# A hybrid decoder layer on eight cores: rsqrt on ScalarE, a PSUM bank of its own for transposes, and a planner with one DMA line per queue

## The chip, the cores and the metric

The kernel runs on one Trainium2 chip, on 8 cores, and each core takes one of the 8 sequences of the batch. Nothing is exchanged between cores. The time is that of the device for the slowest core, in microseconds (us). A core has TensorE (matmuls, in the profile PE, its weight loads PEld), VectorE (DVE), ScalarE (ACT), GpSimd (POOL) and SyncE (SP, which here only issues DMAs).

## The reference

```python
xn = rms_norm(x, ln_g)                                  # x: (8, 4096, 1024) float32
b_gate, c_gate, x_conv, g_conv, x_lru, g_lru = split(xn @ w_in)   # six of 1024 columns
y_conv = b_gate * conv3(c_gate * x_conv)                # causal, depthwise
y_conv = headwise_rms_norm(y_conv, 8, conv_out_g) * silu(g_conv)
u = conv4(x_lru) + lru_conv_b
r, i = sigmoid(u @ w_a + b_a), sigmoid(u @ w_i + b_i)   # 16 blocks of 64x64
a = exp(8 * r * log_sigmoid(lam))
h_t = a_t * h_{t-1} + sqrt(1 - a_t^2) * (i_t * u_t)     # along the sequence
y_lru = headwise_rms_norm(h, 16, lru_out_g) * silu(g_lru)
out = rms_norm(x + concat(y_conv, y_lru) @ w_out, final_g)
```

rms_norm multiplies by rsqrt(mean(x^2) + 1e-6) over the 1024 features of a position.

## The kernel before

**Tiling.** The 4096 positions of a core are cut into 8 chunks (n) of 512, and the columns of w_in into 8 groups (j). A group holds 128 columns of each of the six parts, so it needs 6 projections of 8 matmuls (`proj`, L430). `conv_chunk` makes 128 channels of the convolution branch and `lru_chunk` 128 of the recurrent one, with channels on the partitions and 512 positions along. The results go to yT. When all 16 parts of yT of a chunk are there, `out_tile` does the output projection for 128 positions at a time: two halves of 512 columns with 16 matmuls each (L586), each followed by VectorE's addition of x (L591), and then the final norm. `in_tile` loads 128 positions of x, norms them, transposes them with 8 TensorE transposes (L403) into a PSUM bank and copies them to xnT (L407).

**Norms of positions.** ScalarE squares and sums (L388, L595), VectorE scales and adds eps (L390, L597), GpSimd raises one number per partition to the power -0.5 (L393, L600), and VectorE multiplies (L395, L602). There are 32 input and 32 output tiles, so 64 such steps. The head-wise norms inside the chunks use ScalarE's Ln and Exp on whole tiles (L481 and L483, L561 and L563). ScalarE's functions lie in tables: Ln and Exp are marked "E" in the program, Tanh and Silu "B", and between them stands an ACT_TABLE_LOAD.

**PSUM.** Eight banks: 0 to 3 for the projections in turn, 4 for the gates and the convolution's norm sums, 5 for the recurrent branch's norm sums and the transposes, 6 and 7 for the two halves of an output tile in turn.

**Weights.** A group's weights (1.5 MB in bf16) go to one of three buffers wbuf. The first time they come from w_in_r in float32 through GpSimd's queue, which converts them (`load_group`, L299). In chunk 0 groups 0 and 1 are also stored to a bf16 scratch copy wsc over SP's queue, groups 2 to 4 in chunk 1 and groups 5 to 7 in chunk 2; later loads read this copy over SP's queue. A load into a buffer waits until TensorE has used its old contents and, where there is a store from it, until the store has landed. w_out comes in eight pieces through GpSimd's queue, listed in chunk 1 without any dependence on earlier work.

**What sets the order.** The program lists operations with what they read and write and a planned duration. `Prog.schedule` is a list scheduler: at each step it takes the operation that can start first by its own clock, the lowest index among equals (on ScalarE an operation of the table that is not loaded counts 1 us later). This gives each engine, and each DMA-issuing queue with it, a fixed order. On the chip an engine follows its order and waits at semaphores. The planned times are not used otherwise. A planned DMA starts when the one before it in the planner's line has ended, takes its bytes at 220 GB/s, and is there 2 us later:

```python
            if o.kind == "dma":
                t0 = max(st + o.dur, dma_free)
                dma_free = t0 + o.lat
                o.fin = t0 + o.lat + 2.0
```

Of the kernel before, what the change touches and what calls it, by code (L numbers as in the profile page):

```python
# [9 lines left out]
F32 = mybir.dt.float32  # L10
BF16 = mybir.dt.bfloat16
AF = mybir.ActivationFunctionType
ALU = mybir.AluOpType

ENGS = ("pe", "act", "dve", "pool", "sp")
# [13 lines left out]
class Prog:  # L29
# [35 lines left out]
    def schedule(self, sync_lat=0.15):  # L65
        ops = self.ops
        n = len(ops)
        succ = [[] for _ in range(n)]
        npred = [0] * n
        for o in ops:  # L70
            npred[o.idx] = len(o.deps)
            for d in o.deps:
                succ[d].append(o.idx)
        eng_free = {e: 0.0 for e in ENGS}
        avail = {e: {} for e in ENGS}
        dma_free = 0.0
        for o in ops:
            o.fin = None
            if npred[o.idx] == 0:
                avail[o.eng][o.idx] = 0.0  # L80
        order = {e: [] for e in ENGS}
        done = 0
        cur_tbl = None
        self.nswitch = 0
        while done < n:
            best = None
            for e in ENGS:
                a = avail[e]
                if not a:
                    continue  # L90
                ef = eng_free[e]
                if e == "act":
                    c = min((max(rt, ef) + (TBL_PEN if (ops[i].tbl is not None and ops[i].tbl != cur_tbl) else 0.0), i)
                            for i, rt in a.items())
                else:
                    c = min((max(rt, ef), i) for i, rt in a.items())
                if best is None or c < best[0]:
                    best = (c, e)
            (st, idx), e = best
            del avail[e][idx]  # L100
            o = ops[idx]
            if e == "act" and o.tbl is not None and o.tbl != cur_tbl:
                st = st - TBL_PEN + 1.3
                cur_tbl = o.tbl
                self.nswitch += 1
            o.start = st
            eng_free[e] = st + o.dur
            if o.kind == "dma":
                t0 = max(st + o.dur, dma_free)
                dma_free = t0 + o.lat  # L110
                o.fin = t0 + o.lat + 2.0
            else:
                o.fin = st + o.dur
            order[e].append(idx)
            done += 1
            for s in succ[idx]:
                npred[s] -= 1
                if npred[s] == 0:
                    so = ops[s]
                    rt = 0.0  # L120
                    for d in so.deps:
                        rt = max(rt, ops[d].fin + sync_lat)
                    avail[so.eng][s] = rt
        self.order = order
        self.makespan = max(o.fin for o in ops)
        self.busy = {e: sum(ops[i].dur for i in order[e]) for e in ENGS}
        return order
# [66 lines left out]
TC = 512  # L194
# [6 lines left out]
SPLIT = (2, 5)  # L201
WOUT_N = 1
NPJ = 4
BANKS = {"gr": 4, "gi": 4, "cs": 4, "ls": 5, "tr": 5}
OPB = (6, 7)
LN_HALF = math.log(0.5)

T_MM = 0.245
# [8 lines left out]
T_TINY = 0.15  # L217


def build_program(NT=8, taps=False):  # L220
    S = NT * TC
    NTT = S // 128
    nc = bass.Bass("TRN2", target_bir_lowering=False)
# [16 lines left out]
    es = ExitStack()  # L240
# [4 lines left out]
    idb = sb("idb", [128, 128], BF16)  # L245
# [12 lines left out]
    mhalf = sb("mhalf", [128, 1], F32)  # L258
# [13 lines left out]
    HC = sb("HC", [128, 8, 2], F32)  # L272
    HL = sb("HL", [128, 8, 4], F32)
    HS = sb("HS", [128, 8], F32)
    ps = es.enter_context(nc.psum_tensor("ps", [128, 8, TC], F32))
    bank = [ps[:, b, :] for b in range(8)]
    bank_bf = [ps[:, b, :].bitcast(BF16) for b in range(8)]

    sems = {e: es.enter_context(nc.semaphore("s_" + e)) for e in ("pe", "act", "dve", "pool")}
    dsems = {}  # L280
# [6 lines left out]
    P = Prog()  # L287
# [90 lines left out]
    def in_tile(g):  # L378
        n, tt = divmod(g, 4)
        ns = n % 2  # L380
        if g == 3:
            XB, rX, kX = xr[1], "xr1", "xrl1"
        else:
            s = (g if g < 3 else g - 1) % NXIN
            XB, rX, kX = xin[s], "xin%d" % s, "xin%d" % s
        dma("sp", XB[:], x_d[g * 128:(g + 1) * 128, :], [], [rX], kX, 524288)
        s2 = g % 2
        P.add("act", lambda h: h.activation(out=junk[:], in_=XB[:], func=AF.Square, accum_out=st_i[s2][:, 0:1]),  # L388
              reads=[rX], writes=["junk", "sti%d" % s2], dur=1.15)
        P.add("dve", lambda h: h.tensor_scalar(out=st_i[s2][:, 1:2], in0=st_i[s2][:, 0:1], scalar1=1.0 / D,  # L390
                                               scalar2=EPS, op0=ALU.mult, op1=ALU.add),
              reads=["sti%d" % s2], writes=["sti%db" % s2], dur=T_TINY)
        P.add("pool", lambda h: h.tensor_tensor(out=st_i[s2][:, 2:3], in0=st_i[s2][:, 1:2], in1=mhalf[:], op=ALU.pow),  # L393
              reads=["sti%db" % s2, "mhalf"], writes=["sti%dc" % s2], dur=T_TINY)
        P.add("dve", lambda h: h.scalar_tensor_tensor(out=xn[s2][:], in0=XB[:], scalar=st_i[s2][:, 2:3], in1=lng[:],  # L395
                                                      op0=ALU.mult, op1=ALU.mult),
              reads=[rX, "sti%dc" % s2, "lng"], writes=["xn%d" % s2], dur=1.25)
        ax = BANKS["tr"]

        def emit_T(h):  # L400
            last = None
            for k in range(NK):
                last = h.transpose(out=bank_bf[ax][:, k * 128:(k + 1) * 128], in_=xn[s2][:, k * 128:(k + 1) * 128],  # L403
                                   identity=idb[:])
            return last
        P.add("pe", emit_T, reads=["xn%d" % s2, "idb"], writes=["ps%d" % ax], dur=0.9)
        P.add("dve", lambda h: h.tensor_copy(out=xnT[ns][:, :, tt * 128:(tt + 1) * 128],  # L407
                                             in_=bank_bf[ax].rearrange("p (k t) -> p k t", t=128)),
              reads=["ps%d" % ax], writes=["xnT%d.%d" % (ns, tt)], dur=0.75)

    axc = [0]
    pjc = [0]
# [161 lines left out]
    def out_tile(g):  # L574
        n, tt = divmod(g, 4)
        s = g % 2
        ys = n % 2
        dma("sp", xr[s][:], x_d[g * 128:(g + 1) * 128, :], [], ["xr%d" % s], "xrl%d" % s, 524288)
        for half in range(2):
            b = OPB[opc[0] % len(OPB)]  # L580
            opc[0] += 1

            def emit(h, b=b, half=half):
                last = None
                for c in range(16):
                    last = h.matmul(bank[b], lhsT=yT[ys][:, c, tt * 128:(tt + 1) * 128],  # L586
                                    rhs=wout[:, c, half * 512:(half + 1) * 512], start=(c == 0), stop=(c == 15))
                return last
            P.add("pe", emit, reads=["yT%d.%d" % (ys, c) for c in range(16)] + WOUTR, writes=["ps%d" % b],
                  dur=16 * T_MM)  # L590
            P.add("dve", (lambda h, b=b, half=half: h.tensor_tensor(out=xr[s][:, half * 512:(half + 1) * 512],  # L591
                                                                    in0=bank[b], in1=xr[s][:, half * 512:(half + 1) * 512],
                                                                    op=ALU.add)),
                  reads=["ps%d" % b, "xr%d" % s], writes=["xr%d" % s], dur=T_DVE_PS)
        P.add("act", lambda h: h.activation(out=junk[:], in_=xr[s][:], func=AF.Square, accum_out=st_o[s][:, 0:1]),  # L595
              reads=["xr%d" % s], writes=["junk", "sto%d" % s], dur=1.15)
        P.add("dve", lambda h: h.tensor_scalar(out=st_o[s][:, 1:2], in0=st_o[s][:, 0:1], scalar1=1.0 / D,  # L597
                                               scalar2=EPS, op0=ALU.mult, op1=ALU.add),
              reads=["sto%d" % s], writes=["sto%db" % s], dur=T_TINY)
        P.add("pool", lambda h: h.tensor_tensor(out=st_o[s][:, 2:3], in0=st_o[s][:, 1:2], in1=mhalf[:], op=ALU.pow),  # L600
              reads=["sto%db" % s, "mhalf"], writes=["sto%dc" % s], dur=T_TINY)
        P.add("dve", lambda h: h.scalar_tensor_tensor(out=xr[s][:], in0=xr[s][:], scalar=st_o[s][:, 2:3], in1=fgb[:],  # L602
                                                      op0=ALU.mult, op1=ALU.mult),
              reads=["xr%d" % s, "sto%dc" % s, "fgb"], writes=["xr%d" % s], dur=1.25)
        dma("sp", out_d[g * 128:(g + 1) * 128, :], xr[s][:], ["xr%d" % s], [], "st%d" % s, 524288, final=True)
# [83 lines left out]
```

How the kernel before makes its waits and increments, by code:

```python
    def emit(self, handles, sems, get_dma_sem):  # L129
# [33 lines left out]
                        sem = get_dma_sem(p.dma_key)  # L163
                    else:
                        if p.eng == "pe" and e == "pe" and o.kind != "dma":
                            continue
                        key = ("e", p.eng)
                        sem = sems[p.eng]
                    if need.get(key, (None, 0))[1] < p.count:
                        need[key] = (sem, p.count)
                for key, (sem, val) in need.items():
                    if waited.get(key, 0) < val:
                        h.wait_ge(sem, val)
                        waited[key] = val
                        nwait += 1
                inst = o.emit(h)
# [1 line left out]
                    if o.kind == "dma":  # L178
                        inst.then_inc(get_dma_sem(o.dma_key), 16)
                    else:
                        inst.then_inc(sems[e], 1)
        h = handles["sp"]
        fin = {}
        for i in self.final_dma:
            o = ops[i]
            fin[o.dma_key] = max(fin.get(o.dma_key, 0), o.count)
        for k, v in fin.items():
            h.wait_ge(get_dma_sem(k), v)
        self.nwait = nwait
```

## Time and profile before

| | |
|---|---|
| median of 3 runs | 1226.18 us (1225.93 to 1230.74) |
| profiled execution | 1225.9 us |
| its span, slowest core (core 2) | 1224.9 us |
| spans of the other cores | 1216.9 to 1223.8 us |
| TensorE busy | 1006.4 us (82%) |
| ScalarE busy | 901.3 us (74%) |
| VectorE busy | 854.6 us (70%) |
| GpSimd busy | 515.8 us (42%) |

The profile is of one execution on its slowest core. Busy time is the sum of an engine's instructions; matmuls overlap each other, so TensorE's busy time says more than its work. "Idle before" is the time that the engine stood still before an instruction, and the name behind the arrow is what ended the wait.

### The profile page before, as it was taken

To read this page: it belongs to the slowest core of one execution; us is meant where nothing else is said; L and a number is where in the kernel's file an instruction comes from. 1 tells how busy PE (TensorE), PEld (TensorE's weight loads), DVE (VectorE), ACT (ScalarE), POOL (GpSimd) and SP (SyncE) were. 2 spreads that over 40 slices of the span, in tenths; PEclk is the share of its full clock that TensorE was granted. 3 is DMA by queue.
4 is the path that set the end of the run, shared out by engine and by line. 5 is a ranking of instruction groups with operands and counts; after the bars stand their busy time and mean duration, and the time that the engine had idled before them with its cause. 6 is when DMAs were issued, how large, how long until landed. Compare 5 with 4: busy or idle time off the path is not lost.

```text
span 1224.9 us, 16558 instructions; the slowest of 8 cores (1216.9 to 1224.9 us)
## 1 busy us (share of the span) xinstructions
PE 1006.4 (82%) x4616; PEld 441.6 (36%) x4616; DVE 854.6 (70%) x1123; ACT 901.3 (74%) x1284; POOL 515.8 (42%) x681
## 2 busy tenths in 40 slices
PE   0661789888987998889998899888988988899927
PEld 0320333333433443333343343333434433344403
DVE  1473388886778677787787777877777777778823
ACT  1484478788786777878788788878878787788841
POOL 3233145554446344444444434444444434355420
PEclk9995899999999999999999999999999999999959
DMA  9996846965353963443234322443233233332012
GB/s 195 201 220 121 167 109 161 191 148 155 132 195 55 253 199 118 150 172 138 99 159 171 128 104 115 155 172 128 104 147 138 87 123 131 126 138 87 35 35 103
DMA packets 28438, 170.36 MB, mean 139 GB/s; under 512 B 5422, under 2 KB 5550, under 8 KB 19132
## 3 DMA queue, kind: packets, MB, share of 16 engines
q1 hardware_dynamic: 22636, 138.12, 30.9%
q0 software_dynamic: 5712, 31.20, 15.4%
q8 instruction: 38, 0.62, 0.2%
q14 instruction: 52, 0.43, 0.1%
HBM read 171.14 MB, written 29.36 MB: 164 GB/s over the span
## 4 chain that ended last, share of the span: by engine, by line
PE 27%; DVE 23%; ACT 19%; issue 19%; POOL 7%; DMA 3%; DVEq 1%; ACTq 0%; SPq 0%; POOLq 0%
PE ps L430 18%; PE ps L586 6%; DVE l L516 6%; DVE l L551 5%; POOL l L548 3%; DMA xin<-x 2%; DVE l L565 2%; DVE l L512 2%; POOL yT L568 1%; ACT l L535 1%; ACT L535 1%; ACT l L502 1%; DVE cB L474 1%; DMA wbuf<-w_in_r 1%; ACT l L563 1%
## 5 line engine op out<-in xcount | busy, mean ns | idle before, releaser
L430 PE MATMUL ps<-xnT,wbuf 128*128 128x512 bf16 x3072 | 711.8, 385 | 20.2 <-DMA wbuf<-w_in_r 11.2
L430 PEld LDWEIGHTS ps<-xnT,wbuf 128*128 128x128 bf16 x3072 | 302.5, 99 | 381.1 <-issue 47.9
L586 PE MATMUL ps<-wout,yT 128*128 128x512 bf16 x1024 | 232.4, 382 | 5.7 <-POOL yT L568 4.9
L516 DVE SCALAR_TENSOR_TENSOR l<-l,PAR 128x512 f32<-128x512 f32 x192 | 171.4, 893 | 17.8 <-DVE l L516 0.5
L586 PEld LDWEIGHTS ps<-wout,yT 128*128 128x128 bf16 x1024 | 100.6, 98 | 126.7 <-issue 10.9
L537 POOL TENSOR_TENSOR l<-l 128x512 f32<-128x512 f32 x64 | 70.4, 1100 | 160.3 <-ACT l L535 160.2
L548 POOL TENSOR_TENSOR l<-l 128x512 f32<-128x512 f32 x64 | 88.8, 1388 | 111.5 <-DVE l L545 75.8
L568 POOL TENSOR_TENSOR yT<-l 128x512 bf16<-128x512 f32 x64 | 87.3, 1364 | 86.6 <-DVE l L565 76.4
L551 DVE TENSOR_TENSOR_SCAN l<-l,HS 128x512 f32<-128x512 f32 x64 | 88.0, 1375 | 50.9 <-POOL l L548 50.9
L557 ACT ACTIVATE lH<-l 128x512 bf16<-128x512 f32 x64 | 40.3, 629 | 101.9 <-DVE l L551 96.5
L489 POOL TENSOR_TENSOR yT<-cB,cSG 128x512 bf16<-128x512 f32 x64 | 90.0, 1406 | 57.4 <-DVE cB L486 34.1
L565 DVE SCALAR_TENSOR_TENSOR l<-l,PAR 128x512 f32<-128x512 f32 x64 | 52.8, 825 | 39.6 <-ACT l L563 39.4
L477 ACT ACTIVATE cY<-cB 128x512 bf16<-128x512 f32 x64 | 40.1, 626 | 49.8 <-DVE cB L474 49.7
L559 PE MATMUL ps<-lH,blk 128*128 128x512 bf16 x64 | 26.1, 408 | 53.5 <-ACT lH L557 50.7
L512 DVE TENSOR_SCALAR l<-l,PAR 128x512 f32<-128x512 f32 x64 | 39.1, 612 | 42.2 <-ACT l L502 42.1
L465 DVE SCALAR_TENSOR_TENSOR cB<-cA,PAR,cB 128x512 f32<-128x512 f32 x64 | 64.0, 1000 | 5.9 <-DVE cB L463 0.6
L453 DVE TENSOR_TENSOR cA<-ps,cB 128x512 f32<-128x512 f32 x64 | 43.7, 683 | 30.2 <-PE ps L430 23.3
L403 PE MATMUL ps<-idb,xn 128*128 128x128 bf16 x256 | 22.3, 238 | 51.4 <-DVE xn L395 43.0
L591 DVE TENSOR_TENSOR xr<-ps,xr 128x512 f32<-128x512 f32 x64 | 43.7, 683 | 26.6 <-PE ps L586 26.2
L524 PE MATMUL ps<-lUB,gw 128*128 128x512 bf16 x64 | 24.5, 383 | 44.0 <-DVE lUB L522 38.6
L445 ACT ACTIVATE cB<-ps 128x512 f32<-128x512 f32 x64 | 37.6, 587 | 30.0 <-PE ps L430 30.0
L602 DVE SCALAR_TENSOR_TENSOR xr<-xr,sto,fgb 128x1024 f32<-128x1024 f32 x32 | 41.9, 1310 | 24.5 <-POOL sto L600 24.5
(75 smaller groups left out, 1476.9 us busy)
## 6 DMA issues: line engine op xcount, KB each, us to landing
wbuf<-wsc SPq DMA_DIRECT2D x47, 1536.0 KB, 6.8
wbuf<-w_in_r POOLq DMA_DIRECT2D x17, 1536.0 KB, 15.4
xr<-x SPq DMA_DIRECT2D x33, 512.0 KB, 5.5
out<-xr SPq DMA_DIRECT2D x32, 512.0 KB, 2.7
xin<-x SPq DMA_DIRECT2D x31, 512.0 KB, 7.7
wsc<-wbuf SPq DMA_DIRECT2D x8, 1536.0 KB, 9.5
wout<-w_out_r POOLq DMA_DIRECT2D x8, 512.0 KB, 52.9
lng<-ln_g SPq DMA_DIRECT2D x1, 512.0 KB, 13.8
```

The source lines that it names most:

```text
L430: last = h.matmul(bank[b], lhsT=wbuf[wslot][:, k, col0:col0 + 128], rhs=xnT[ns][:, k, :], start=(k == 0), stop=(k == NK - 1))
L453: P.add("dve", lambda h: h.tensor_tensor(out=A[:, 2:TC + 2], in0=bank[b_c], in1=Bt[:], op=ALU.mult), reads=["ps%d" % b_c, rB], writes=[rA] ...
L465: P.add("dve", lambda h: h.scalar_tensor_tensor(out=Bt[:], in0=A[:, 1:TC + 1], scalar=pw(1), in1=Bt[:], op0=ALU.mult, op1=ALU.add), reads= ...
L489: P.add("pool", lambda h: h.tensor_tensor(out=yT[ys][:, j, :], in0=Bt[:], in1=SG[:], op=ALU.mult), reads=[rB, rSG], writes=["yT%d.%d" % (y ...
L512: P.add("dve", lambda h: h.tensor_scalar(out=T2[:], in0=T1[:, 3:TC + 3], scalar1=pw(6), scalar2=pw(7), op0=ALU.mult, op1=ALU.add), reads=[ ...
L516: P.add(eng, (lambda h, k=k: h.scalar_tensor_tensor(out=T2[:], in0=T1[:, 3 - k:TC + 3 - k], scalar=pw(6 - k), in1=T2[:], op0=ALU.mult, op1 ...
L537: P.add("pool", lambda h: h.tensor_tensor(out=T1[:, 0:TC], in0=T3[:], in1=T3[:], op=ALU.mult), reads=[r3], writes=[r1, r1h], dur=T_POOL_TT)
L548: P.add("pool", lambda h: h.tensor_tensor(out=T4[:], in0=T4[:], in1=T1[:, 0:TC], op=ALU.mult), reads=[r4, r1, r1h], writes=[r4], dur=T_POO ...
L551: P.add("dve", lambda h: h.tensor_tensor_scan(out=T2[:], data0=T3[:], data1=T4[:], initial=HS[:, j:j + 1], op0=ALU.mult, op1=ALU.add), rea ...
L565: P.add("dve", lambda h: h.scalar_tensor_tensor(out=T2[:], in0=T2[:], scalar=pw(12), in1=T4[:], op0=ALU.mult, op1=ALU.mult), reads=[r2, r4 ...
L568: P.add("pool", lambda h: h.tensor_tensor(out=yT[ys][:, 8 + j, :], in0=T2[:], in1=T5[:], op=ALU.mult), reads=[r2, r5], writes=["yT%d.%d" % ...
L586: last = h.matmul(bank[b], lhsT=yT[ys][:, c, tt * 128:(tt + 1) * 128], rhs=wout[:, c, half * 512:(half + 1) * 512], start=(c == 0), stop=( ...
```

## The change

Three edits. The planner keeps the time at which the DMA line is free for each issuing queue and no longer one for all. The power of -0.5 on GpSimd becomes Ln and then Exp with scale -0.5 on ScalarE, marked "E", in `in_tile` and in `out_tile`. The transposes get a PSUM tensor of their own in bf16 (psT, 2 KB per partition, which is one bank), the float32 tensor shrinks to seven banks, and the output projection uses bank 6 for both halves.

```diff
-        dma_free = 0.0
+        dma_free = {e: 0.0 for e in ENGS}
...
-                t0 = max(st + o.dur, dma_free)
-                dma_free = t0 + o.lat
+                t0 = max(st + o.dur, dma_free[e])
+                dma_free[e] = t0 + o.lat
...
-BANKS = {"gr": 4, "gi": 4, "cs": 4, "ls": 5, "tr": 5}
-OPB = (6, 7)
+BANKS = {"gr": 4, "gi": 4, "cs": 4, "ls": 5}
+OPB = (6,)
...
-    ps = es.enter_context(nc.psum_tensor("ps", [128, 8, TC], F32))
-    bank = [ps[:, b, :] for b in range(8)]
-    bank_bf = [ps[:, b, :].bitcast(BF16) for b in range(8)]
+    ps = es.enter_context(nc.psum_tensor("ps", [128, 7, TC], F32))
+    psT = es.enter_context(nc.psum_tensor("psT", [128, 2 * TC], BF16))
+    bank = [ps[:, b, :] for b in range(7)]
...
-        P.add("pool", lambda h: h.tensor_tensor(out=st_i[s2][:, 2:3], in0=st_i[s2][:, 1:2], in1=mhalf[:], op=ALU.pow),
-              reads=["sti%db" % s2, "mhalf"], writes=["sti%dc" % s2], dur=T_TINY)
+        P.add("act", lambda h: h.activation(out=st_i[s2][:, 3:4], in_=st_i[s2][:, 1:2], func=AF.Ln), tbl="E",
+              reads=["sti%db" % s2], writes=["sti%dd" % s2], dur=0.25)
+        P.add("act", lambda h: h.activation(out=st_i[s2][:, 2:3], in_=st_i[s2][:, 3:4], func=AF.Exp, scale=-0.5), tbl="E",
+              reads=["sti%dd" % s2], writes=["sti%dc" % s2], dur=0.25)
...
-                last = h.transpose(out=bank_bf[ax][:, k * 128:(k + 1) * 128], in_=xn[s2][:, k * 128:(k + 1) * 128],
+                last = h.transpose(out=psT[:, k * 128:(k + 1) * 128], in_=xn[s2][:, k * 128:(k + 1) * 128],
...
-        P.add("pe", emit_T, reads=["xn%d" % s2, "idb"], writes=["ps%d" % ax], dur=0.9)
+        P.add("pe", emit_T, reads=["xn%d" % s2, "idb"], writes=["psT"], dur=0.9)
...
-                                             in_=bank_bf[ax].rearrange("p (k t) -> p k t", t=128)),
-              reads=["ps%d" % ax], writes=["xnT%d.%d" % (ns, tt)], dur=0.75)
+                                             in_=psT[:].rearrange("p (k t) -> p k t", t=128)),
+              reads=["psT"], writes=["xnT%d.%d" % (ns, tt)], dur=0.75)
```

`out_tile` has the same replacement of its power with st_o in place of st_i.

## Rows read from the trace of the kernel before

**Rows 1.** The page, busy time, share of the span and instructions of each engine.
```profile
PE 1006.4 (82%) x4616; PEld 441.6 (36%) x4616; DVE 854.6 (70%) x1123; ACT 901.3 (74%) x1284; POOL 515.8 (42%) x681
```
**Rows 2.** Busy time in two stretches; the columns are in the first line.
```profile
core 2: us, PE busy (x) PEld busy (x) DVE busy (x) ACT busy (x) POOL busy (x), PEclk, DMA share, GB/s
103.00:118.00 15.00, 2.56 (x17) 1.65 (x17) 5.50 (x7) 5.28 (x9) 4.37 (x8) 0.50 0.29 75
712.50:851.80 139.30, 125.69 (x578) 54.92 (x577) 106.19 (x141) 112.39 (x160) 60.36 (x81) 0.98 0.37 136
```
**Rows 3.** Timeline of PE and DVE around two output tiles.
```profile
650.70 0.38 PE L559 MATMUL ps<-lH,blk 128*128 128x512 bf16 x1
653.27 0.68 DVE L591 TENSOR_TENSOR xr<-ps,xr 128x512 f32<-128x512 f32 x1
...
713.14 3.62 PE L586 MATMUL ps<-wout,yT 128*128 128x512 bf16 x16
718.26 0.69 DVE L591 TENSOR_TENSOR xr<-ps,xr 128x512 f32<-128x512 f32 x1
```
**Rows 4.** The chain that ended last, by engine.
```profile
PE 27%; DVE 23%; ACT 19%; issue 19%; POOL 7%; DMA 3%; DVEq 1%; ACTq 0%; SPq 0%; POOLq 0%
```
**Rows 5.** Timelines of SP, PE and POOL, start: start us, us, instruction.
```profile
36.46 10.57 SPq L299 DMA_DIRECT2D wsc<-wbuf  x2
...
82.69 0.61 PE L403 MATMUL ps<-idb,xn 128*128 128x128 bf16 x8
83.47 0.62 POOL L299 DMA_DIRECT2D wbuf<-w_in_r  x1 [1.02 <-PE ps L403]
...
113.67 1.15 POOL L299 DMA_DIRECT2D wbuf<-w_in_r  x2
...
129.25 1.01 PE L430 MATMUL ps<-xnT,wbuf 128*128 128x512 bf16 x2 [11.20 <-DMA wbuf<-w_in_r]
```
**Rows 6.** The chain that ended last, in order of time, tail.
```profile
1187.29 30.46 PE ps L586 x128
...
1217.84 0.70 DVE xr L591
...
1220.18 0.56 POOL sto L600
```
**Rows 7.** Landing times: wsc from 36.46, from 46.7; wout from 35.5; wbuf from 113.67; xin.
```profile
DMA to landing us min/median/max: 40.5/40.5/40.5
DMA to landing us min/median/max: 36.1/36.1/36.1
DMA to landing us min/median/max: 60.4/61.6/62.8
DMA to landing us min/median/max: 15.4/20.7/26.0
DMA to landing us min/median/max: 18.7/25.9/28.6
```
**Rows 8.** Timeline around 36 us.
```profile
35.77 0.68 DVE L407 COPY xnT<-ps 128x1024 bf16<-128x1024 bf16 x1
...
36.60 1.01 PE L403 MATMUL ps<-idb,xn 128*128 128x128 bf16 x8 [1.81 <-DVE xnT L407]
```
**Rows 9.** Groups by line: count, busy us, mean ns, idle before and its releasers.
```profile
L393 POOL TENSOR_TENSOR sti<-sti,mhalf 128x1 f32<-128x1 f32 x32 | 25.1, 786 | 43.7 <-DVE sti L390 43.7
L600 POOL TENSOR_TENSOR sto<-sto,mhalf 128x1 f32<-128x1 f32 x32 | 18.0, 562 | 57.2 <-DVE sto L597 57.2
L403 PE MATMUL ps<-idb,xn 128*128 128x128 bf16 x256 | 22.3, 238 | 51.4 <-DVE xn L395 43.0 <-ACT l L561 4.9 <-DVE xnT L407 1.8
L526 ACT ACT_TABLE_LOAD x40 | 51.3, 1283 | 1.9 <-PE ps L524 1.2
```
**Rows 10.** Timeline of ACT, the first instructions.
```profile
7.01 1.28 ACT L334 ACT_TABLE_LOAD   x1 [7.01 <-DVE PAR L331]
8.31 0.22 ACT L334 ACTIVATE PAR<-PAR 128x8 f32<-128x8 f32 x1
8.67 0.31 ACT L336 ACTIVATE PAR<-PAR,oneb 128x8 f32<-128x8 f32 x1
```

More of the change, by code:

```diff
@@ L397, in in_tile @@
               reads=[rX, "sti%dc" % s2, "lng"], writes=["xn%d" % s2], dur=1.25)
-        ax = BANKS["tr"]
         def emit_T(h):
@@ L599, in out_tile @@
               reads=["sto%d" % s], writes=["sto%db" % s], dur=T_TINY)
-        P.add("pool", lambda h: h.tensor_tensor(out=st_o[s][:, 2:3], in0=st_o[s][:, 1:2], in1=mhalf[:], op=ALU.pow),
-              reads=["sto%db" % s, "mhalf"], writes=["sto%dc" % s], dur=T_TINY)
+        P.add("act", lambda h: h.activation(out=st_o[s][:, 3:4], in_=st_o[s][:, 1:2], func=AF.Ln), tbl="E",
+              reads=["sto%db" % s], writes=["sto%dd" % s], dur=0.25)
+        P.add("act", lambda h: h.activation(out=st_o[s][:, 2:3], in_=st_o[s][:, 3:4], func=AF.Exp, scale=-0.5), tbl="E",
+              reads=["sto%dd" % s], writes=["sto%dc" % s], dur=0.25)
         P.add("dve", lambda h: h.scalar_tensor_tensor(out=xr[s][:], in0=xr[s][:], scalar=st_o[s][:, 2:3], in1=fgb[:],
```

## The prediction

> **What bounds the kernel now.** I read the page first [rows 1]: TensorE is the busiest engine (82% of the span), ScalarE follows with 74%, VectorE with 70%, GpSimd has 42%. No engine is full. The windows view says where the loss is [rows 2]. From about 200 to 1110 us the kernel repeats itself: one chunk of 512 positions takes 139.3 us, with TensorE 125.7 us busy and ScalarE 112.4. A run of 16 matmuls lasts 3.62 us and a single one 0.38, so they come (3.62 - 0.38)/15 = 0.216 us apart, 3.45 us for 16 [rows 3]. A chunk has 384 for the projections, 128 for the output and 24 small ones: 536 x 0.216 = 116 us and four groups of transposes. TensorE is ahead, but ScalarE has only 27 us of slack in 139. The chain of waits [rows 4] agrees: it goes over TensorE for 27% of the span, VectorE 23%, ScalarE 19%, "issue" 19%, GpSimd 7%. It is a ring of engines that wait for each other in an order fixed beforehand, and not one bound. I therefore count extra work on ScalarE or TensorE at a share, not in full, in this part.
>
> Two stretches are different. **The start**: from 103 to 118 us the DMA engines are 29% busy and TensorE does 2.6 us of work [rows 2], and then TensorE waits 11.2 us for a weight load, to 129.25 us [rows 5]. The load had been issued only at 113.67, behind GpSimd's other instructions. **The tail**: the last 128 output matmuls run without a break for 30.46 us (1187.29 to 1217.75), then one normalisation ends the kernel [rows 6].
>
> **The change part by part.**
>
> *1. The planner's DMA model (the start).* The planner only fixes the order of instructions on each engine. Before, it put all transfers in one line; now each queue has a line of its own. Chunk 0 uses weight groups 0 to 7 through three buffers. Buffers 0 and 1 are also stored to the scratch copy, and the loads of groups 3 and 4 must wait for these stores. The stores were issued at 36.46 and 46.7 us and took 40.5 and 36.1 us [rows 7], so they had landed by 77.0 and 82.8. GpSimd issued one load at 83.47 (group 5's, whose buffer has no store), and the two that TensorE needed first at 113.67 [rows 5, 7]. They were thus 31 us late by order alone. In the old plan the stores stood in line behind all casts and the eight loads of wout; in the new one they stand on SP's line only, so their planned end is much earlier and the loads of groups 3 and 4 move ahead in GpSimd's order. In the new order they wait for the real landing of the stores, about 77 and 83 us, and stand in the POOL queue behind wout, whose last part lands at 35.5 + 62.8 = 98.3 us [rows 7]. Loads one after the other take 15.4 and then 26.0 - 15.4 = 10.6 us [rows 7], 13 on average: group 3 at 98.3 + 13 = 111 instead of 129 us, a gain of 18 us for that group. For the whole chunk the DMA engines are the limit, and what can be won is their idle time: 15 us x (1 - 0.29) = 10.7 us [rows 2], and a little at 140 us. I take -12 us, bounds 0 (GpSimd is held up by something else) and -25.
>
> What speaks against it: the same plan believes that x tiles land early. Three tiles are issued on SP from 27.8 us on and take 18.7 to 28.6 us [rows 7], so they land at 50 to 56 us. The new plan has them some 2.4 us apiece behind the first tiles (its own cost of a tile), and so puts ScalarE's square of tile 4 among the first instructions of group 0. ScalarE would stand there from about 38 to about 54 us, with the evacuations of four banks behind it, and TensorE behind these; GpSimd would stand before the load of group 3 to 77 us with its multiplications behind it. Both shift groups 0 to 2 by up to 16 us, from their end at 82.7 (the transposes of tile 4 follow at 82.69 [rows 5]) to 99. That is still before 111, so I cost it at nothing; if the weights are there earlier, it is what is late next. The Trainium skill (DMA: Bandwidth & Descriptors, section "Issuing engines are not separate DMA queues") says that DMAs of the sync, scalar and gpsimd engines all run on the same 16 DMA engines and interleave, which is the opposite of the new model. By that rule the old model's single line is nearer the truth, and the sum would have +16 here in place of -12 (the second rival). The trace agrees: an x tile took up to 28.6 us on SP's queue while the POOL queue was loading weights [rows 7].
>
> *2. One bank for the output projection.* The transposes take bank 7's place, and both halves of an output tile now use bank 6: the second 16 matmuls wait until VectorE has added the first.
> In the tail nothing else is there to fill. One turn is the drain of the last matmul (0.38 - 0.22 = 0.16), 0.09 to VectorE (1217.75 to 1217.84), 0.69 for the addition, and 0.15 from VectorE's end to TensorE's start (35.77 + 0.68 to 36.60) [rows 3, 6, 8]: 1.09 us, and 7 turns between 8 halves give +7.6 us. VectorE's normalisation of a tile (1.28 us) ends before the next half is done, since a half takes 3.45 us more. Bounds 6 and 10.
> Inside the loop there are 28 pairs. Today the second half starts 0.2 to 1.6 us after the first one's last matmul; in one pair the first half is done at 713.14 + 3.45 = 716.6, and the addition ends at 718.26 + 0.69 = 718.95 [rows 3], so the second could not start before 719.1. The pairs differ: there the addition starts 1.7 us after the half, in another pair 653.27 - 650.70 = 2.6 us [rows 3], in the quickest 0.3; over the 23 pairs from 402 to 1160 us, of which these are two, the mean is 1.2, so that the second half could start 1.2 + 0.69 + 0.15 = 2.05 us after the first. Bounds: 0, if the planner puts a projection between (8 x 0.216 = 1.73 us), and 28 x 1.6 = 45 us, if nothing fills. Projections are plentiful in the next group (24 matmuls in a row follow the pair), so I take the uncovered 2.05 - 1.73 = 0.32 us x 28 = 9 us, half of it in TensorE's existing idle time: +5.
>
> *3. The transposes' own bank.* They shared bank 5 with the sums of the LRU norm. TensorE waited 4.9 us for ScalarE L561 before transposes [rows 9]: at most -4.9, and I take -2, as such waits are mostly passed on.
>
> *4. rsqrt moves to ScalarE.* It removes 64 GpSimd instructions (25.1 + 18.0 = 43.1 us) [rows 9], of an engine with 58% free. GpSimd stood 43.7 + 57.2 us before them waiting for VectorE; that too goes, with the delay it gave to the copies and products behind. It adds 128 ScalarE instructions. The nearest row is the 128x8 Exp, 0.22 us, and from its end to the next dependent one 8.67 - 8.53 = 0.14 us [rows 10]. A pair is 0.22 + 0.14 + 0.22 = 0.58 us against GpSimd's 0.56 in the last tile [rows 6]: the chain of one tile stays the same, so the tail's normalisation is worth 0. ScalarE gains 64 x 0.58 = 37 us over the kernel, 4.6 in each chunk, which leaves 22 of 27 us of slack. Now a waiting instruction stands in ScalarE's queue: behind it are evacuations of PSUM banks, which TensorE needs, where behind GpSimd's stood products that were rarely urgent. Bounds: 0 or a few us less (all of it in the slack, GpSimd's relief on top), and 37 us in full. As ScalarE has 19% of the chain and a part of "issue" is its own, I take a quarter: +9.
> Table loads: Ln and Exp run from one table, and Tanh and Silu from another; 40 loads stand before L526 alone, 1.283 us each [rows 9]. If every pair forced one more switch, it would be 64 x 1.28 = 82 us of ScalarE. The planner counts a switch and prefers what fits the table loaded, and a norm in the right half of the rhythm costs none; I take 0 in the sum and keep up to 82 x 1/2 = 41 for the range. The Trainium skill (ScalarE: Activation LUTs, section "What ACT_TABLE_LOAD costs") has 2.66 us for a switch, with a drain of 1.38 behind the load; by it the worst case would be 64 x 2.66 = 170 us. The trace shows no such drain: the load at 7.01 ends at 8.29 and the Exp begins at 8.31 [rows 10].
>
> **Sum**, against the profiled execution's own 1225.9 us (its span is 1224.9; the median of the runs is 1226.2, so the two can be compared directly): 1225.9 - 12 + 7.6 + 5 - 2 + 9 = 1233.5 us.
>
> **Rivals.**
> *The start decides (faster).* The weights come 18 to 25 us earlier, and ScalarE's and GpSimd's slack takes the new instructions. For: the DMA engines stand idle at 103 to 118, and ScalarE has 27 us free in a chunk. Against: the ring of waits. 1225.9 - 22 + 7.6 + 2 - 2 + 2 = 1213.5. It decides as soon as the gain of the start is over 15 us while parts 2 and 4 together stay under 5 in the loop.
> *The early order stands in the way (slower).* ScalarE and GpSimd wait in order for x tiles and stores that the plan has too early, and the work of groups 0 to 2 is late when the weights come: +16 (38 to 54 us) in place of -12. 1225.9 + 16 + 7.6 + 5 - 2 + 9 = 1261.5. For: 28.6 us for a tile. Against: TensorE has nothing to do from 83 to 129 anyway. It decides when the shift is over the 28 us between 82.7 and 111.
> *More table loads or waits on ScalarE in the loop (slower).* Half a load per pair, all on the path: 1233.5 + 32 x 1.28 = 1274 at worst, 1254 at half.
> *The DMA model doesn't do what it says.* The order at the start stays, and the rest is as in the sum: 1245. If parts 2 and 4 are hidden as well, the tail alone is left and it is 1226 + 6 = 1232.
>
> **How the numbers follow.** The forecast's own case (1226 to 1241) has 0.42; the faster rival 0.25; the early order in the way 0.10; more loads 0.10; the unchanged start 0.13. The likeliest is 1233.5, given as 1234. Below 1206 or above 1260 I leave about 2 in 10, so the range is 1206 to 1260; the likeliest case's own is 1226 to 1241. A difference under 0.5% (1220.0 to 1232.3) can't be told from none here. Faster by more than that: the faster rival and a little of the forecast's case, 0.29. Within: 0.27. Slower: 0.44.
>
> **What would show it.** Start: GpSimd's loads of groups 3 and 4 at 77 to 90 us and no longer at 113.67, and TensorE back at group 3 at about 111; if ScalarE stands before L388 from 38 to 54 us, the second rival has begun. Tail: 16 matmuls, a gap of 1.1 us, 16 matmuls, the stretch 38 us long in place of 30.46. Loop: TensorE waiting for VectorE L591 some 0.3 us a pair; a chunk between 139.3 and 142 us; ScalarE at 117 us a chunk, and about 24 table loads in it as now. The forecast is wrong if a chunk's length moves by more than 2 us in either direction, since there are over seven of them and a new order can do this through waits that no row of before shows.

## The result, and the profile after

The changed kernel takes 1259.7 us (median; range 1258.3 to 1262.7) against 1228.9 for the kernel before, timed together with it: a ratio of 1.0256, 95% interval 1.0239 to 1.0273. (Executions in which one die ran at a lower granted clock, some per cent longer, are left out of the ranges and of the medians of the last table.) The forecast was 1234 and slower by more than 0.5%; the direction is right and 1259.7 is at the very edge of the range, but the change is four times the forecast one (+31 against +8 us). The page of the changed kernel is of core 7, which like core 6 had a granted TensorE clock of 0.94, the other six having 0.954 to 0.957; I compare core 2 with core 2, whose clock was 0.955 both times (span 1224.9 before, 1252.7 after).

Where the 27.8 us of core 2 came from can be read off one instruction that every group has, VectorE's scan (L551). The first scan of a chunk began at:

| us, core 2 | chunk 1 | chunk 2 | chunk 7 | last scan | last addition L591 |
|---|---|---|---|---|---|
| before | 235.4 | 373.2 | 1066.3 | 1180.5 | 1217.8 |
| after | 260.9 | 401.2 | 1084.2 | 1201.2 | 1245.6 |
| later by | 25.6 | 28.0 | 17.9 | 20.6 | 27.8 |

So the start (all that lies before chunk 2's first scan) costs 28.0 us, the five chunks from 2 to 6 give 10.1 back (138.6 us a chunk before, 136.6 after), the last chunk costs 2.7, and the tail 7.1.

**The start.** ScalarE's timeline (core 2 of the changed kernel): start us, us, instruction, and in brackets the idle time before it and its releaser.

```profile
24.20 1.06 ACT L388 ACTIVATE junk<-xin 128x1024 bf16<-128x1024 f32 x1 [14.99 <-DMA xin<-x]
...
46.80 1.06 ACT L388 ACTIVATE junk<-xin 128x1024 bf16<-128x1024 f32 x1 [13.85 <-DMA xin<-x]
...
55.72 1.06 ACT L388 ACTIVATE junk<-xin 128x1024 bf16<-128x1024 f32 x1 [6.92 <-DMA xin<-x]
...
68.85 1.06 ACT L388 ACTIVATE junk<-xin 128x1024 bf16<-128x1024 f32 x1 [8.74 <-DMA xin<-x]
...
117.44 1.06 ACT L388 ACTIVATE junk<-xin 128x1024 bf16<-128x1024 f32 x1 [9.06 <-DMA xin<-x]
...
121.20 0.19 ACT L393 ACTIVATE sti<-sti 128x1 f32<-128x1 f32 x1
```

The waits of the first 160 us on the same core: engine, line and what it waited for, us in total, times, the longest.

```profile
ACT junk L388 <- DMA xin<-x: 76.5, 10, 15.0
...
PE ps L524 <- ACT sti L393: 32.4, 3, 20.0
```

The squares shown are those of tiles 0, 4, 5, 6 and 10. Of the ten waits three belong to tiles 0 to 2 (15.4 us). Those were there before too, when the same list had:

```profile
ACT junk L388 <- DMA xin<-x: 16.8, 2, 15.2
```

New are the seven for tiles 4 to 10, 61.1 us together. ScalarE stands before each until its x tile has landed, and the evacuations of banks stand behind. TensorE waits in turn: 32.4 us for instructions (L393) that ScalarE has in its order behind such squares, the longest until 121.55, behind the square of 117.44. TensorE's clock is no rival cause here: over the first 160 us it was granted 0.81, against 0.84 before. GpSimd's and TensorE's rows, to be held against [rows 5]:

```profile
71.76 0.53 POOL L299 DMA_DIRECT2D wbuf<-w_in_r  x1 [0.45 <-PE ps L479]
94.81 0.59 POOL L299 DMA_DIRECT2D wbuf<-w_in_r  x1 [2.10 <-PE psT L403]
...
121.93 5.88 PE L430 MATMUL ps<-xnT,wbuf 128*128 128x512 bf16 x16
...
152.65 11.06 PE L430 MATMUL ps<-xnT,wbuf 128*128 128x512 bf16 x40
```

The weight loads did move ahead, to 71.76 and 94.81 from 113.67, as the prediction had it. It was of no use: the projections of groups 0 to 2 ended at about 127.8 and not at 82.7, and group 3 began at 152.65 and not at 129.25, with no wait for a DMA before it.

**The tail.** TensorE's last output matmuls, which were one unbroken row before [rows 6]:

```profile
1207.95 5.57 PE L586 MATMUL ps<-wout,yT 128*128 128x512 bf16 x16 [4.05 <-POOL yT L568]
1214.46 3.61 PE L586 MATMUL ps<-wout,yT 128*128 128x512 bf16 x16 [0.95 <-DVE xr L591]
1219.09 3.61 PE L586 MATMUL ps<-wout,yT 128*128 128x512 bf16 x16 [1.01 <-DVE xr L591]
1223.65 3.61 PE L586 MATMUL ps<-wout,yT 128*128 128x512 bf16 x16 [0.95 <-DVE xr L591]
```

Each half begins 4.56 us after the last one in place of 3.45: a gap of 1.1 us, seven times.

**The loop.** Busy time in the five chunks 2 to 6, to be held against the chunk in [rows 2] times five; the columns are the same.

```profile
401.20:1084.20 683.00, 614.74 (x2855) 268.70 (x2854) 531.47 (x693) 549.85 (x860) 304.28 (x362) 0.99 0.45 142
```

ScalarE has 72 instructions more than before in five chunks (860 against 788) and is busy for the same 550 us: the 80 new ones are 0.20 us each, 16 us, and 7 table loads fewer give 9 us of this back (109 against 116; 178 against 194 in the whole kernel). The last tile's pair:

```profile
1247.89 0.20 ACT L600 ACTIVATE sto<-sto 128x1 f32<-128x1 f32 x1 [0.35 <-DVE sto L597]
1248.19 0.20 ACT L602 ACTIVATE sto<-sto 128x1 f32<-128x1 f32 x1
```

### The profile page after: what moved, and what is told of

Same layout as the page of the kernel before. It is cut to its first block, busy times and chain, and to the rows that moved or that the text cites. A ratio compares the mean times of both kernels' runs of the same rounds, so it can differ in the third digit from the quotient of the medians.

```text
span 1261.5 us, 16653 instructions; the slowest of 8 cores (1250.5 to 1261.5 us)
## 1 busy us (share of the span) xinstructions
PE 1028.2 (82%) x4616; PEld 444.2 (35%) x4616; DVE 853.5 (68%) x1123; ACT 897.0 (71%) x1396; POOL 498.1 (39%) x617
## 4 chain that ended last, share of the span: by engine, by line
PE 29%; ACT 21%; DVE 19%; issue 16%; DMA 8%; POOL 5%; DVEq 0%; ACTq 0%; SPq 0%; POOLq 0%
PE ps L430 18%; PE ps L586 8%; DMA xin<-x 8%; DVE l L551 4%; DVE l L516 2%; POOL l L548 2%; DVE cB L465 2%; ACT L561 2%; ACT l L561 2%; DVE cB L474 2%; ACT cA L481 1%; DVE xn L397 1%; POOL yT L489 1%; ACT l L563 1%; ACT l L539 1%
## 5 line engine op out<-in xcount | busy, mean ns | idle before, releaser
L430 PE MATMUL ps<-xnT,wbuf 128*128 128x512 bf16 x3072 | 731.8, 392 | 18.0 <-DVE xnT L407 12.8
L516 DVE SCALAR_TENSOR_TENSOR l<-l,PAR 128x512 f32<-128x512 f32 x192 | 159.5, 831 | 13.6 <-DVE l L512 0.3
L537 POOL TENSOR_TENSOR l<-l 128x512 f32<-128x512 f32 x64 | 70.8, 1105 | 181.4 <-ACT l L535 169.1
L568 POOL TENSOR_TENSOR yT<-l 128x512 bf16<-128x512 f32 x64 | 97.0, 1516 | 86.1 <-DVE l L565 85.3
L489 POOL TENSOR_TENSOR yT<-cB,cSG 128x512 bf16<-128x512 f32 x64 | 98.8, 1544 | 63.1 <-DVE cB L486 51.0
L548 POOL TENSOR_TENSOR l<-l 128x512 f32<-128x512 f32 x64 | 94.3, 1474 | 70.9 <-DVE l L545 35.2
L551 DVE TENSOR_TENSOR_SCAN l<-l,HS 128x512 f32<-128x512 f32 x64 | 82.7, 1293 | 50.7 <-POOL l L548 45.4
L565 DVE SCALAR_TENSOR_TENSOR l<-l,PAR 128x512 f32<-128x512 f32 x64 | 56.7, 886 | 50.2 <-ACT l L563 42.7
L388 ACT ACTIVATE junk<-xin 128x1024 bf16<-128x1024 f32 x31 | 32.6, 1051 | 80.6 <-DMA xin<-x 79.4
L455 POOL COPY HC<-cA 128x2 f32<-128x2 f32 x64 | 20.0, 312 | 152.7 <-DVE cA L453 134.4
L591 DVE TENSOR_TENSOR xr<-ps,xr 128x512 f32<-128x512 f32 x64 | 43.6, 681 | 49.8 <-PE ps L586 49.8
L465 DVE SCALAR_TENSOR_TENSOR cB<-cA,PAR,cB 128x512 f32<-128x512 f32 x64 | 69.1, 1079 | 5.0 <-POOL HC L455 0.3
L486 DVE SCALAR_TENSOR_TENSOR cB<-cB,PAR,cA 128x512 f32<-128x512 f32 x64 | 55.8, 872 | 19.7 <-ACT cA L483 13.6
```

The lines of the kernel that those rows point to most:

```text
L430: last = h.matmul(bank[b], lhsT=wbuf[wslot][:, k, col0:col0 + 128], rhs=xnT[ns][:, k, :], start=(k == 0), stop=(k == NK - 1))
L465: P.add("dve", lambda h: h.scalar_tensor_tensor(out=Bt[:], in0=A[:, 1:TC + 1], scalar=pw(1), in1=Bt[:], op0=ALU.mult, op1=ALU.add), reads= ...
L486: P.add("dve", lambda h: h.scalar_tensor_tensor(out=Bt[:], in0=Bt[:], scalar=pw(11), in1=A[:, 0:TC], op0=ALU.mult, op1=ALU.mult), reads=[r ...
L489: P.add("pool", lambda h: h.tensor_tensor(out=yT[ys][:, j, :], in0=Bt[:], in1=SG[:], op=ALU.mult), reads=[rB, rSG], writes=["yT%d.%d" % (y ...
L516: P.add(eng, (lambda h, k=k: h.scalar_tensor_tensor(out=T2[:], in0=T1[:, 3 - k:TC + 3 - k], scalar=pw(6 - k), in1=T2[:], op0=ALU.mult, op1 ...
L537: P.add("pool", lambda h: h.tensor_tensor(out=T1[:, 0:TC], in0=T3[:], in1=T3[:], op=ALU.mult), reads=[r3], writes=[r1, r1h], dur=T_POOL_TT)
```

## The experiments

Each is timed against the kernel before on the same chip (1228 to 1229 us). All compute the whole reference.

### Each part alone, and the change without its DMA model

The change has three parts, so four kernels are enough to see who costs what: the changed kernel with the first hunk of the diff undone (one_line), and the kernel before with only the first hunk (queues_only), only Ln and Exp in place of GpSimd's power (rsqrt_only), and only psT with `OPB = (6,)` (banks_only).

```diff
 # one_line: the changed kernel, and
-        dma_free = {e: 0.0 for e in ENGS}
+        dma_free = 0.0
```

> The changed kernel with the planner's old single DMA line; rsqrt on ScalarE and the banks stay changed. Theory A (the early x tiles and stores in the new plan hold ScalarE and GpSimd at the start): TensorE comes back to weight group 3 at about 130 us instead of 155, chunk 1 begins some 24 us earlier, and the time is about 1226 to 1232 us. Theory B (the rsqrt instructions that wait in ScalarE's queue make the start late, whatever the DMA model): the start stays late and the time is about 1255 us. Both expect the tail's 7 us to stay.

> The kernel before with one DMA line per queue in the planner and nothing else changed. Theory A: ScalarE stands before the squares of x tiles 4 and 5 from 33 us on, group 3 starts near 150 us and the time is about 1250 us (1226 + 24). Theory B: with rsqrt on GpSimd, ScalarE is not held, and the time is 1215 to 1230 us.

> The kernel before with rsqrt as Ln and Exp on ScalarE and nothing else changed. Theory A: the loop is no slower, since a chunk of the changed kernel took 136.5 us against 138.7; 1220 to 1230 us. Theory B: slower by 10 us and more, most of it before 200 us. My prediction had +9.

> The kernel before with the transposes' own bank and one bank for the output projection. Both theories: the tail is longer by 7 us (eight halves with a gap of about 1 us). In the loop the prediction had +5 - 2; theory A expects about 0 there, so 1230 to 1236 us.

| kernel | median us | ratio to before, 95% |
|---|---|---|
| one_line (rsqrt and banks) | 1224.4 | 0.996 (0.994 to 0.998) |
| queues_only | 1250.6 | 1.018 (1.016 to 1.020) |
| rsqrt_only | 1196.8 | 0.975 (0.972 to 0.977) |
| banks_only | 1240.0 | 1.009 (1.006 to 1.012) |

For the start, theory A holds and B falls: in queues_only rsqrt is on GpSimd, and ScalarE still stands before x tiles in the first 160 us of core 2,

```profile
ACT junk L388 <- DMA xin<-x: 64.4, 10, 14.9
```

and group 3 begins at 143.9 to 152.0 us, depending on the core. In one_line it begins at 120.9 on core 2, where the changed kernel has 152.65, and its time is 2 us under theory A's range. The DMA model costs 22 us alone and 35 on top of the others (42 on core 2, 1210.8 against 1252.7 us). rsqrt alone does not hurt the start (group 3 at 122.5 us on core 2, 129.25 before), and with it the kernel is 32 us faster, which neither I nor theory A had (1220 to 1230). Nor did I expect 1240 for the banks. And the parts do not add: -32 + 11 + 22 = +1, and the change measures +31. From rsqrt_only to one_line, that is for the banks, it is 28 us, where banks_only shows 11. The 11 themselves are more than the tail's 7.

### Is it the x tiles?

```diff
 # late_x: the changed kernel, and
-                o.fin = t0 + o.lat + 2.0
+                o.fin = t0 + o.lat + 2.0 + (25.0 if o.name == "late" else 0.0)
...
-        dma("sp", XB[:], x_d[g * 128:(g + 1) * 128, :], [], [rX], kX, 524288)
+        dma("sp", XB[:], x_d[g * 128:(g + 1) * 128, :], [], [rX], kX, 524288, name="late" if 4 <= g < 12 else "")
```

> The changed kernel, with the planner told that the x tiles 4 to 11 land 25 us later than it thinks (nothing on the chip is changed by that but the order). Theory A (at the start ScalarE waits in order for x tiles that the plan has too early): the 76 us that ScalarE waits for x tiles fall to under 35, group 3 starts at or before 130 us in place of 155, and the time is 1220 to 1235 us. Theory C (it is the stores and weight loads in GpSimd's and SP's order that are late): the start stays late, 1250 us and more.

1230.8 us, 29 less than the changed kernel. In its first 160 us on core 2, ScalarE waits 16.1 us for x tiles, and TensorE begins group 3 at 122.89:

```profile
ACT junk L388 <- DMA xin<-x: 16.1, 3, 14.5
```

```profile
122.89 9.82 PE L430 MATMUL ps<-xnT,wbuf 128*128 128x512 bf16 x40
```

So 29 of the 35 us that the per-queue line costs go with ScalarE's order before x tiles, and theory C falls as the main cause. But even with this repaired, the per-queue line does not give what I had counted on. The kernel to compare with is one_line, with the same instructions and the single line: it takes 6 us less (1224.4), and its group 3 begins no later, though it waits for its weights:

```profile
120.88 11.29 PE L430 MATMUL ps<-xnT,wbuf 128*128 128x512 bf16 x39 [5.98 <-DMA wbuf<-w_in_r]
```

A part of theory C can be seen in late_x, too. GpSimd stands in order before a weight load until the store from its buffer has landed:

```profile
81.96 0.59 POOL L299 DMA_DIRECT2D wbuf<-w_in_r  x1 [14.31 <-DMA wsc<-wbuf]
```

Its products stand behind it, and VectorE's scan waits 13.3 us for one of them. Whether this makes the 6 us was not tested.

### What carries rsqrt's gain, and what the single bank costs

```diff
 # rsqrt_powkept: rsqrt_only, and before each Ln
+        P.add("pool", lambda h: h.tensor_tensor(out=pw_i[:, 0:1], in0=st_i[s2][:, 1:2], in1=mhalf[:], op=ALU.pow),
+              reads=["sti%db" % s2, "mhalf"], writes=["pwi"], dur=T_TINY)
...
 # rsqrt_one_out_bank: rsqrt_only, and
-OPB = (6, 7)
+OPB = (6,)
...
 # pow_planned: the kernel before, and (for L393 and L600)
-              reads=["sti%db" % s2, "mhalf"], writes=["sti%dc" % s2], dur=T_TINY)
+              reads=["sti%db" % s2, "mhalf"], writes=["sti%dc" % s2], dur=0.55)
```

> The kernel with rsqrt alone on ScalarE (1196.8 us), and GpSimd's power executed as well, into a number nobody reads. Theory D (the gain of 32 us is GpSimd's: 43 us of work and 101 us of waiting in its order gone): back to 1215 us and more. Theory E (the gain comes from the order in which the planner now puts everything, or from ScalarE's quicker answer): the time stays within 1190 to 1205 us.

> rsqrt alone on ScalarE, and the output projection with one bank (bank 7 unused, transposes still share bank 5). If the single bank is what costs 28 us between this kernel's base (1196.8) and the one with both bank edits (1224.4): 1215 to 1230 us, 7 of it in the tail and some 3 a chunk in the loop. If the transposes' own bank costs it by another order: 1200 to 1208 us.

> The kernel before with only the planned duration of GpSimd's power changed from 0.15 to its measured 0.55 us: the same instructions in another order. Theory E' (a new order alone moves the time by tens of us): more than 6 us away from before, in either direction. Theory F (order alone is worth little, the moved instructions matter): within 6 us of before.

1197.5, 1219.8 and 1209.2 us. With GpSimd's powers kept, nothing is lost: they are busy for 50 us there, in 64 instructions that nobody waits for, and cost nothing. Theory D falls. The single output bank costs 23 us here, and 5 us are left for the transposes' own bank, up to 1224.4. Of the 23, the tail has 7 and the five chunks 2 to 6 some 15 (135.8 us a chunk against 132.8 on core 2), but TensorE's own waits for VectorE's addition (L591) from 200 to 1130 us are only 5.4 us there. And pow_planned has the same instructions on the same engines as the kernel before, in another order, and is 1.5% faster (ratio 0.985, 0.983 to 0.987). Only the table loads follow the order, and it has 4 more of them (198 against 194). A chunk takes 135.4 us in it (chunks 2 to 6), 132.8 in rsqrt_only, 138.6 before. An order alone is thus worth 19 us, as much as parts of the change.

### How wide is the draw, and two repairs

```diff
 # one_line_tail2: one_line, and
-            b = OPB[opc[0] % len(OPB)]
+            b = (6, 0)[half] if n == NT - 1 else OPB[opc[0] % len(OPB)]
...
 # rsqrt_wout_late: rsqrt_only, and
-            dma("pool", wout[...], src[...], [],
+            dma("pool", wout[...], src[...], ["yT0.%d" % (4 + q)],
...
 # rsqrt_plan20: rsqrt_only with dur=0.20 for 0.25 at Ln and Exp
 # rsqrt_measured_plan: rsqrt_only, and
-T_MM = 0.245
+T_MM = 0.216
...
-T_DVE_TT = 0.70
-T_DVE_TS = 0.45
+T_DVE_TT = 0.82
+T_DVE_TS = 0.62
...
-T_SCAN = 1.25
-T_POOL_TT = 1.20
+T_SCAN = 1.37
+T_POOL_TT = 1.37
```

> rsqrt on ScalarE and the banks changed, the planner's old single line (1224.4 us), and the last chunk's output halves in banks 6 and 0 in turn. If the tail's gaps are worth what the prediction says (7.6 us): 1217 us, the last 128 matmuls in 30.5 us again, and the loop as it was.

> rsqrt alone on ScalarE (1196.8 us), and the eight loads of w_out wait for products of chunk 0, so that they no longer stand in front of weight groups 3 and 4 in GpSimd's queue. The prediction held that 11 to 25 us lie in the start: group 3 then begins before 115 us in place of 129 and the time is 1175 to 1187 us. If the order of the loads after the stores is what binds, group 3 stays at about 125 us and the time near 1195.

> rsqrt alone on ScalarE (1196.8 us), with the planned duration of the new Ln and Exp 0.20 us (as measured) in place of 0.25; the same instructions in another order. If 1197 us is a property of where rsqrt is done, within 5 us of it. If it is one draw among orders, anywhere from 1190 to 1225 us.

> rsqrt alone on ScalarE, with the planned durations of matmuls, VectorE's and GpSimd's operations set to what the trace shows (0.216, 0.62 to 0.82, 1.37 us in place of 0.245, 0.45 to 0.70, 1.20). If a plan nearer to the chip gives a better order: 1180 to 1192 us. If order is a draw: 1190 to 1225.

one_line_tail2: 1214.7 us, 9.7 less than one_line. The tail is one row again:

```profile
1167.07 30.24 PE L586 MATMUL ps<-wout,yT 128*128 128x512 bf16 x128 [4.05 <-POOL yT L568]
```

rsqrt_wout_late: 1205.0 us, 8 more than rsqrt_only, so a miss. The start did move:

```profile
108.75 10.34 PE L432 MATMUL ps<-xnT,wbuf 128*128 128x512 bf16 x40
```

On core 2 group 3 began 14 us earlier than in rsqrt_only (122.5), and the first scan of chunk 1 came at 209.5 in place of 226.6. But that of chunk 2 came at 372.9 in place of 362.0: chunk 1 took 163 us and not 135. The time was given back and more. It is not the loads of w_out themselves, which were now issued from 139.8 to 186.5 us, before this stretch. Much of it lies from 270 to 300 us, where TensorE is busy for 17.1 us (29.3 in rsqrt_only) and waits 9.43 us in one piece for ScalarE; why the order is so there I did not follow up.

rsqrt_plan20: 1213.7 us. An edit of 0.05 us in a planned duration costs 17 us. rsqrt_only's 1196.8 is thus no property of ScalarE as the place of rsqrt.

rsqrt_measured_plan: 1141.5 us, 0.930 of before (0.927 to 0.933), far below what I expected. A chunk takes 123.8 us on core 2 (first scans at 369.2 and 988.1); TensorE is busy for 96.5% of the time from 362 to 1026 us:

```profile
362.00:1026.00 664.00, 640.75 (x3053) 289.78 (x3051) 581.29 (x736) 555.69 (x895) 354.72 (x389) 1.00 0.44 153
```

The old plan had matmuls 13% longer than the trace, and the trace has VectorE's and GpSimd's operations 10 to 38% longer than the old plan. I take it that its order left VectorE's and GpSimd's results too little time and TensorE stood before them; the total is shown, this reading of it is not. Another reading stands beside it, not separated from it: the new order has 25 table loads fewer (161 against 186 in rsqrt_only), 32 us less work for ScalarE.

### The parts again, under the better plan

The same five constants (and 0.55 for GpSimd's power) in the kernel before, in one_line and in the changed kernel, and rsqrt_measured_plan with 0.20 for Ln and Exp.

> The kernel before, planned with measured durations (matmul 0.216, VectorE 0.62 to 0.82, GpSimd 1.37, its power 0.55 us); the same instructions in another order. With rsqrt on ScalarE this plan gave 1141.5 us. If the place of rsqrt is worth little in itself: 1135 to 1150 us. If it is worth what it was in the old plan (32 us): 1165 to 1180 us.

> rsqrt on ScalarE, the transposes' own bank and one output bank, the old single line, planned with measured durations. The tail's 7 us are sure: 1149 us. If the single output bank costs in the loop by its wait for VectorE (23 us in all in the old plan): 1160 us and more. If its cost in the loop was order: 1145 to 1153 us.

> The changed kernel, planned with measured durations. The per-queue line makes the x tiles of the next chunk too early in the plan whatever the other durations are, so theory A has it 20 to 35 us slower than the single line with the same durations, nearly all of it before the second chunk's first scan. If that loss, too, was a draw: within 10 us of it.

> rsqrt alone on ScalarE, measured durations, Ln and Exp planned at 0.20 in place of 0.25 us. In the old plan this small edit moved the time by 17 us. If a plan nearer to the chip is also less of a draw: within 6 us of 1141.5. If not: up to 20 us away.

| rsqrt on | banks | DMA line | old durations | measured durations |
|---|---|---|---|---|
| GpSimd | old | one | 1228.9; 1209.2 with 0.55 | 1144.7 (1143.9 to 1160.3) |
| ScalarE | old | one | 1196.8; 1213.7 with 0.20 | 1141.5; 1147.6 with 0.20 |
| ScalarE | new | one | 1224.4 | 1151.2 (1150.4 to 1154.3) |
| ScalarE | new | per queue | 1259.7 | 1159.3 (1158.3 to 1163.0) |

The medians in the last column are of three or four executions each, with the range in brackets. The ratios to before are 0.936 (95%: 0.928 to 0.944), 0.930 and 0.935, 0.937 (0.933 to 0.941), 0.944 (0.940 to 0.949).

Against what was expected: before_measured lies in the case of a place worth little, one_line_measured in the case of order, rsqrt_measured20 is 6.1 us away, at the limit of its 6, and after_measured is 8 us over one_line_measured, within the 10 of the draw and no 20 to 35 as theory A had. The largest result is before_measured: the same instructions on the same engines as the kernel before, in another order (and with 173 table loads for 194), are 6% faster. In the measured plan the pieces are small: rsqrt's place is worth 3 us either way by these medians (before_measured's is uncertain, see its range), the banks cost 4 to 10, the per-queue line 8. The draw between two nearly equal plans is 6 us, so no total among these is clearly more than it. Only the place of the last can be seen: on core 2 the first scan of chunk 1 begins at 260.1 in after_measured and at 225.9 in one_line_measured, ScalarE waits 66.2 us for x tiles in the first 160 us against 15.0, and of the 34 us 20 are left at chunk 2 (382.7 and 362.8) and 15 at chunk 7. The loss at the start stands under another order, the 20 to 35 us in the total do not.

## Why the prediction was wrong, point by point

**The start (-12 forecast, +28.0 measured).** This is the step that failed. The prediction said that the loads of groups 3 and 4 would move ahead, and they did. It also said that ScalarE would stand before x tile 4, and costed this at nothing, as groups 0 to 2 would shift by up to 16 us, from 82.7 to 99, and end before the weights at 111. They shifted by 45 us, to 127.8. I had counted one wait of 16 us; there were seven, 61.1 us in all, because the x tiles 4 to 10, of the next two chunks, come late in the same way, and each square in the order stops the evacuations behind it again. By the prediction's own condition (a shift over 28 us decides) the rival "the early order stands in the way" was what happened. Its price was set at +16. The +28.0 is what all three edits leave at the start; for the DMA line alone the pairs of kernels give +22 (queues_only against before) and +35 (the changed kernel against one_line). Its chance, 0.10, was too low. That its sum, 1261.5, is 2 us from the result is luck: it is made of +16 at the start and +12 in the loop, and the runs have +28.0 and -10.1. The direction of the forecast came true by luck as well, as its largest term had the wrong sign. The gain of 12 us that the sum counted did not show even with the waits for x tiles gone, in late_x: earlier weight loads did not bring group 3 forward against one_line. The section "Issuing engines are not separate DMA queues" of the Trainium skill (DMA: Bandwidth & Descriptors) spoke for this rival: DMAs of all issuing engines run on the same 16 DMA engines and interleave. The run agrees with it: with both queues at work an x tile issued at 27.66 was waited for until 46.8, while the 16 DMA engines were 98% busy (30 to 60 us).

**One output bank, tail (+7.6 forecast, +7.1 measured).** Right in mechanism and size. Two banks in the last chunk alone bring the 30.24 us back; they gave 9.7 us in the time.

**One output bank, loop (+5), own bank for transposes (-2).** Not to be settled by the changed kernel alone. Under the old durations the two bank edits cost 11 us on one base and 28 on the other, under the measured ones 4 to 10, with 7 in the tail each time. For the loop this leaves about nothing to 20 us, depending on the order around it. The wait that I priced was not too small: TensorE stood 4.4 us before output halves for VectorE's addition in the changed kernel (200 to 1130 us), and I had counted 9 us of it at half. It is the wrong model because the edit also changes the whole order: in rsqrt_one_out_bank the chunks 2 to 6 are 15 us longer than in rsqrt_only, with only 5.4 us of such waits. The 4.9 us that TensorE stood for L561 before transposes are gone, but no gain shows in the time.

**rsqrt on ScalarE (+9).** As timed alone, the sign was wrong. The pair takes 0.50 us from its start to its end and not 0.58, no additional table loads came (178 for 194), and with rsqrt_only the kernel was 32 us faster. How much of this is its place stays partly open: a new order of unchanged instructions gave 19 us, another plan of the same kernel took 17 back, and under the measured plan the difference is 3 us either way with a draw of 6. No pair of plans shows a cost clear of the draw, and a gain of its own is not shown either.

**What I did not see at all.** The prediction's last sentence named it as a way to be wrong, that a new order moves a chunk by more than 2 us. It did, by 2.0 in the changed kernel and 5.8 in rsqrt_only. I priced each edit by its own instructions, while each also redraws the order of some 16,600 instructions. An order alone was worth 17 and 19 us here, one each way, and 83 with the measured durations (1144.7 against 1227.7 for the kernel before, timed beside it). The planner's durations stood in the code beside the measured ones of the trace (0.245 for 0.216, 0.45 for 0.6 to 0.7, 1.20 for 1.39): that was the row to look at.

**A reading that was off.** A chunk has 32 small matmuls (four kinds, eight groups) and not 24, so 544 in all and 117.5 us of TensorE's work in place of 116. Nothing in the sum rests on it.

## What to carry to other kernels

Where a planner writes the order, hold its durations and its landing times against the trace before anything else: the constants set to measured values gave 5 to 8% on four kernels here, more than any edit of the work. Time a small edit of such a kernel at two or three nearly equal plans; a single one cannot tell an edit of 10 us from the draw. And a transfer that a plan has too early is not harmless: an in-order engine stops at its consumer, again for each tile, and everything queued behind is late, so count the waits and do not price only the first.

## What the runs showed of the hardware

A Ln or Exp on one number per partition takes 0.20 us on ScalarE, against 0.55 for GpSimd's power, and the next dependent one starts 0.30 us after the first began (1247.89 and 1248.19). 64 such powers kept on GpSimd, with nobody waiting, cost nothing (1197.5 against 1196.8 us). With nothing but another order than rsqrt_only's, and by it 25 table loads fewer, TensorE was busy for 96.5% of 664 us at a granted clock of 1.00, where rsqrt_only had 91% of its five chunks (362.0 to 1026.2 us) at 0.99.
